# First stages and prompt attention in one block, with three kinds of transfers in other queues or in two parts

## The chip, the cores and the metric

The kernel runs on one core of a Trainium2 chip. It is one launch; the metric is the device time of that launch in microseconds, as a median over several executions. Five engines work side by side: TensorE (PE; PEld is its weight load), VectorE (DVE), ScalarE (ACT), GpSimd (POOL) and SyncE (SP). SP only issues transfers and waits. Transfers run on 16 DMA engines. SP's transfers are in queue q1, ACT's in q10, GpSimd's in q0 (its descriptors are made by software).

## The reference, cut to what matters

One layer of a streaming encoder: 1024 prompt rows and 8 x 16 sample rows, 1024 wide, all float32.

```
h = rmsnorm(x); z = h @ w_in                  # columns q_a k_a v_a q_b k_b v_b g_b gate_a gate_b
A = softmax(q_a k_a^T / 8 + bias) v_a         # chunk band: own 64 rows and 512 before; 8 heads of 64
B = retention(rope(q_b), rope(k_b), v_b)      # 4 heads, state 128 x 256 each, chunkwise
x += (sigmoid(gate_a) * (A @ w_proj_a) + sigmoid(gate_b) * (norm(B) * silu(g_b) @ w_proj_b)) @ w_out
x += moe(rmsnorm(x))                          # 4 groups of 8 experts, top 1 group, top 2 in it
x += (p @ w_ple_proj) * sigmoid(rmsnorm(x) @ w_ple_gate)
y = rmsnorm(x)
```

It also returns the keys and values, the retention state after the prompt and the updated states of the 8 samples (`state_s`: 8 of 512 KB).

## The kernel before, in words

The rows are 9 tiles of 128 (8 of the prompt, 1 with all samples). A float32 product is made of three fast products (`split_product`, lines 161 to 163): high by high, high by low, low by high.

Stage a (in `stage_ab`) makes q, k and v of branch A for each tile and stores the split input rows to `hx_scratch`, q to `qz_scratch`, k to `kT_scratch` and v to `v_all`. It also writes the skewed bias table `bias_skew_scratch`. Stage b makes the retention of the 8 prompt tiles. `retain_samples` (lines 949 to 1145) makes that of the sample tile: its outputs (normalised by `rows_normed`, which needs a power made by GpSimd at line 1065) and its 8 new states in 4 rounds (L1102), the even four first.

From there on PE's gaps are filled by a guest, class `Hosted`: the columns g_b, gate_a and gate_b of z, in 54 units (6 column panels by 9 tiles) of 8 slabs of 3 matmuls each. Unit u needs its input tile `hx` (1024 KB, `load_rows`, L913), and SP may issue that only when unit u-2 is done, as there are two buffers. ACT evicts each unit (L923) and SP stores 256 KB of z (L918). Units 0 to 5 run inside `retain_samples` (`LEAD` = 48 slabs), the others inside `stage_c`, in an order written out by hand: 12 slabs for the first pairs of heads, then 10. A new panel of w_in (2048 KB) is needed every 9 units; panel 1 is loaded by `H.load(sp, 1)` (L893) onto the space of the even states, and its high half is written by ACT (L902) onto the space of the odd states.

`retain_samples` ends with SP's waits for stores. Then the block ends: all engines meet in a barrier. `stage_c` begins in a second block, with SP adding the starting credits of all its counters (`s.credit`, `e.credit`), and PE waits for `kv_in` before the attention of tile 0. Each engine runs its own instructions strictly in order, and so does each issue of a transfer on the engine that makes it. In the sample part SP's order is: `kT` and `vA` (2304 KB each, L1017 and L1018), q of tile 0, then for each unit the next `hx`, the z store, after unit 1 the 8 bias loads (L1033), after unit 3 the row store (L1037) and four even state stores (L990), and at unit 5 the panel load, two odd state stores and the load for unit 7. ACT issues the other two odd stores.

Of the kernel before, what the change touches and what calls it, by code (L numbers as in the profile page):

```python
# [12 lines left out]
P = 128  # L13
# [338 lines left out]
def stage_ab(c):  # L352
# [83 lines left out]
    with nc.Block() as block:  # L436
        @block.gpsimd
        def _(pool):
            s.credit(pool)
            pool.wait_ge(ident_in, 32)  # L440

            def tile(t, b, ahead):
                pool.wait_ge(*ms_ready(t))
                nc.gpsimd.tensor_tensor(rstd[:, t:t + 1], ms[:, b:b + 1], c.half[:, 0:1], ALU.pow).then_inc(*rstd_ready.inc)
                pool.wait_ge(*k_out(t - 2))
                pool.wait_ge(*v_out(t - 2))
                nc.gpsimd.tensor_tensor(row_rstd[:, b:b + 1], ms[:, b:b + 1], c.half[:, 0:1], ALU.pow).then_inc(*rstd_ready.inc)
            tile(0, 0, True)
            r.credit(pool)
            for t in range(1, NT):  # L450
                tile(t, t % 2, True)

        @block.sync
        def _(sp):
            def load(t, b):
                if not (isinstance(t, int) and t == 0):
                    sp.wait_ge(*hT_ready(t - 2))
                sp.dma_start(xT[:, b].rearrange("p k n -> p (k n)"), row(c.i["xT_all"], t)).then_inc(*xT_in.inc(b))
                if not (isinstance(t, int) and t == 0):
                    sp.wait_ge(*ssq_ready(t - 2))  # L460
                sp.dma_start(x[:, b, :], row(c.i["x_all"], t)).then_inc(*x_in.inc(b))

            load(0, 0)
            sp.dma_start(c.half, c.const("halfneg")).then_inc(ident_in, 16)
            sp.dma_start(c.ident, c.const("ident")).then_inc(ident_in, 16)

            def load_weights(n):
                sp.dma_start(w[:, n, :].rearrange("p (k m) -> p k m", k=4),
                             slabs(c.i["w_in"][0], CQA + n // 2 * WA, CQA + (n // 2 + 1) * WA)[:, 4 * (n % 2):4 * (n % 2) + 4, :]).then_inc(w_in[n], 16)

            def load_gain(g, name, sem):
                sp.dma_start(g, c.i[name][0].rearrange("(k p) -> p k", p=P), allow_slow_non_contiguous=True).then_inc(sem, 16)

            load_weights(0)
            load_gain(c.g_mix, "norm_mix_g", mix_in)
            for n in range(1, 6):
                load_weights(n)
            load(1, 1)
            sp.dma_start(table, c.i["rel_reversed"]).then_inc(table_in, 16)
            load_gain(c.g_ple, "norm_ple_g", c.consts_in)  # L480
            load_gain(c.g_ret, "ret_norm_g", c.consts_in)
            load_panel(sp, 0)
            load_panel(sp, 1)

            def tile(t, b, ahead):
                last = isinstance(t, int) and t == NT - 1
                if ahead:
                    load(t + 2, b)
                sp.wait_ge(*lo_ready(t))
                sp.dma_start(row(c.hx, t), c.high(hx[:, b]).rearrange("p a k n -> p (a k n)")).then_inc(*hx_stored.inc(b))  # L490
                if last:
                    sp.wait_ge(*proj_done(t, 1))
                    load_panel(sp, 2)
                    load_hx(sp, 0, 0)
                    load_hx(sp, 1, 1)
                sp.wait_ge(*k_out(t))
                sp.dma_start(row(c.o["k_all"], t), k[:, b, :]).then_inc(*k_stored.inc(b))
                if last:
                    sp.wait_ge(*proj_done(t, 2))
                    load_rot(sp, 0, 0)  # L500
                    load_rot(sp, 1, 1)
                    sp.dma_start(decay, c.const("decay_p")).then_inc(tables_in, 16)
                    sp.dma_start(qdec, c.const("qdec_p")).then_inc(tables_in, 16)
                    sp.dma_start(kdec, c.const("kdec_p")).then_inc(tables_in, 16)
                    sp.wait_ge(*proj_done(t, 3))
                    load_panel(sp, 3)
                sp.wait_ge(*v_out(t))
                sp.dma_start(row(c.o["v_all"], t), vs[:, b, :]).then_inc(*v_stored.inc(b))
                sp.wait_ge(*qz_ready(t))
                sp.dma_start(row(c.qz, t), qz[:, b].rearrange("p h n -> p (h n)")).then_inc(*qz_stored.inc(b))  # L510
                sp.wait_ge(*kT_out(t))
                sp.dma_start(c.kT_kept[:, :, ds(t * P, P)], kT[:, b]).then_inc(*kT_stored.inc(b))
            in_pairs(sp, NT, tile, peel=3)

        @block.scalar
        def _(act):
            def square(t, b):
                act.wait_ge(*x_in(t, b))
                act.wait_ge(*ms_ready(t - 2))
                nc.scalar.activation(x[:, b, :], x[:, b, :], ACT.Square, accum_out=ssq[:, b:b + 1]).then_inc(*ssq_ready.inc)  # L520

            def hi(t, b):
                act.wait_ge(*proj_done(t - 2))
                act.wait_ge(*hx_stored(t - 2, b))
                for h in range(2):
                    act.wait_ge(*hT_ready(t, h + 1))
                    nc.scalar.activation(c.exact(hx[:, b, 0, 4 * h:4 * h + 4]), hT[:, b, 4 * h:4 * h + 4], ACT.Copy).then_inc(*hi_ready.inc)

            def weights_hi(ns):
                for n in ns:  # L530
                    act.wait_ge(w_in[n], 16)
                    nc.scalar.activation(c.exact(w_hi[:, n]), w[:, n], ACT.Copy).then_inc(w_hi_ready, 1)

            def tile(t, b, ahead):
                if ahead or t == NT - 2:
                    square(t + 1, 1 - b)
                act.wait_ge(*proj_done(t, 1))
                act.wait_ge(*qT_done(t - 1))
                act.wait_ge(*rstd_ready(t))
                nc.scalar.activation(q, ps[:, 2, :], ACT.Copy, scale=row_rstd[:, b:b + 1]).then_inc(*q_out.inc)  # L540
                act.wait_ge(*proj_done(t, 2))
                act.wait_ge(*k_stored(t - 2, b))
                nc.scalar.activation(k[:, b, :], ps[:, 3, :], ACT.Copy, scale=row_rstd[:, b:b + 1]).then_inc(*k_out.inc)
                if ahead or t == NT - 2:
                    hi(t + 1, 1 - b)
                if isinstance(t, int) and t == NT - 3:
                    act.wait_ge(skew_stored, 16)
                    panel_hi(act, 0)
                if isinstance(t, int) and t == NT - 1:
                    act.wait_ge(*hT_ready(t))  # L550
                    panel_hi(act, 1)
            hi(0, 0)
            weights_hi([0])
            square(0, 0)
            weights_hi(range(1, 6))
            far = BAND - 1
            act.wait_ge(table_in, 16)
            nc.scalar.activation(skewed[:, 0:far], table[:, 0:1].to_broadcast([HA, far]), ACT.Copy).then_inc(skewed_done, 1)
            nc.scalar.activation(skewed[:, far:SKEW], table, ACT.Copy).then_inc(skewed_done, 1)
            act.wait_ge(skewed_done, 2)  # L560
            act.dma_start(c.skew, skewed.unsqueeze(1).to_broadcast([HA, DEC_S, SKEW])).then_inc(skew_stored, 16)
            in_pairs(act, NT, tile, peel=3)

        @block.vector
        def _(dve):
            def gained(t, b):
                if isinstance(t, int) and t == 0:
                    dve.wait_ge(mix_in, 16)
                dve.wait_ge(*xT_in(t, b))
                dve.wait_ge(*lo_ready(t - 2))  # L570
                for h in range(2):
                    nc.vector.tensor_tensor(hT[:, b, 4 * h:4 * h + 4, :], xT[:, b, 4 * h:4 * h + 4, :],
                                            gain(c.g_mix, 4 * h, 4 * h + 4), ALU.mult).then_inc(*hT_ready.inc)

            def mean_square(t, b):
                dve.wait_ge(*ssq_ready(t))
                dve.wait_ge(*rstd_ready(t - 2))
                nc.vector.tensor_scalar(ms[:, b:b + 1], ssq[:, b:b + 1], 1.0 / D, EPS, ALU.mult, ALU.add).then_inc(*ms_ready.inc)
# [567 lines left out]


SCALE = HDA ** -0.5


def stage_c(c, block):

# [2002 lines left out]
```

## Time and profile before

| | |
|---|---|
| runs (3) | 1954.08, 1958.93, 1961.63 us; median 1958.93 |
| profiled execution | 1956.78 us, of it span 1955.0 us |
| PE busy | 1859.5 us, 95% of the span |
| DVE, ACT, POOL busy | 1124.5, 841.2, 199.1 us |
| stage a and b, samples | 0 to about 483 us |
| prompt attention (`stage_c`) | from 489.96 us |

The busy shares are means over stages with different limits. PE is the engine with nearly no idle time, so what counts is where PE waits and at which clock it runs. The page's slices of 49 us are too coarse for that; the timeline of single instructions is used.

### The profile page before, as it was taken

The page shows a single profiled execution, that of the slowest core. Times are in us where ns is not written, and L with a number is a line of the kernel's source. Part 1 is how long each engine was busy: PE and PEld are TensorE (multiplying, and loading weights), DVE is VectorE, ACT ScalarE, POOL GpSimd, SP SyncE. Part 2 cuts the span into 40 slices and gives each one's busy share as a digit, 9 for nine tenths or more (in the row PEclk, how much of TensorE's full clock was granted, in tenths as well). Part 3 has the DMA queues.
Part 4 walks back from the last instruction along what each step waited for, and adds up shares of the span by engine and source line. Part 5 has one row for each costly group of instructions (what it writes and reads, how often), then busy time and mean ns, then how long its engine had stood idle before and what let it go on. Part 6 is the DMA issues. An engine that isn't in the chain of part 4 may idle for free. (4 is left out here: it accounts for less than half of the span.)

```text
span 1955.0 us, 26441 instructions
## 1 busy us (share of the span) xinstructions
PE 1859.5 (95%) x9542; PEld 1520.6 (78%) x9542; DVE 1124.5 (58%) x1389; ACT 841.2 (43%) x1026; POOL 199.1 (10%) x235
## 2 busy tenths in 40 slices
PE   6999999998999999988999997899999999999598
PEld 5888888875777777766888886788888888888486
DVE  5344333343333454435445435698989898888674
ACT  4123000010343444434222213587778877877442
POOL 1000111120000000001222001100000000000220
PEclk9999999999999999999999998899999999999799
DMA  9656111179879756595334427599999999998761
GB/s 346 229 179 244 60 70 47 57 274 330 291 241 335 268 197 212 168 361 205 112 145 147 177 110 317 221 383 400 400 392 397 399 399 396 397 404 333 253 200 76
DMA packets 122271, 497.32 MB, mean 254 GB/s; under 512 B 17872, under 2 KB 33752, under 8 KB 99416
## 3 DMA queue, kind: packets, MB, share of 16 engines
q1 hardware_dynamic: 111360, 469.24, 64.7%
q0 software_dynamic: 7200, 18.88, 2.8%
q10 hardware_dynamic: 3640, 8.26, 1.1%
q8 instruction: 44, 0.72, 0.2%
q14 instruction: 27, 0.22, 0.0%
HBM read 411.53 MB, written 92.14 MB: 258 GB/s over the span
## 5 line engine op out<-in xcount | busy, mean ns | idle before, releaser
L2673 DVE TENSOR_TENSOR expert_w_rounded<-arena,expert_w_rounded 128x2048 fp32r<-128x2048 f32 x126 | 283.0, 2289 | 31.0 <-ACT expert_w_rounded L2608 28.9
L162 PE MATMUL psum<-expert_w_rounded,expert_x_rounded 128*128 128x512 f32 x640 | 250.0, 391 | 0.0
L2608 ACT ACTIVATE expert_w_rounded<-arena 128x2048 fp32r<-128x2048 f32 x126 | 233.9, 1911 | 0.0
L161 PE MATMUL psum<-expert_w_rounded,expert_x_rounded 128*128 128x512 f32 x504 | 202.1, 401 | 0.0
L163 PE MATMUL psum<-expert_w_rounded,expert_x_rounded 128*128 128x512 f32 x504 | 197.0, 391 | 0.0
L161 PE MATMUL psum<-host_w_rounded,host_x_rounded 128*128 128x512 f32 x432 | 177.2, 410 | 11.7 <-DMA host_x_rounded<-hx_scratch 6.1
L162 PE MATMUL psum<-host_w_rounded,host_x_rounded 128*128 128x512 f32 x432 | 170.8, 395 | 0.0
L163 PE MATMUL psum<-host_w_rounded,host_x_rounded 128*128 128x512 f32 x432 | 170.6, 395 | 0.0
L162 PEld LDWEIGHTS psum<-expert_w_rounded,expert_x_rounded 128*128 128x128 f32 x640 | 120.9, 189 | 23.4
L1333 DVE SCALAR_TENSOR_TENSOR arena<-psum,arena 128x640 f32<-128x640 f32 (+4 forms) x64 | 41.8, 653 | 168.8 <-PE psum L1502 168.8
L2608 ACT ACTIVATE first_gate_rounded<-arena 128x2048 fp32r<-128x2048 f32 x64 | 119.1, 1918 | 1.6 <-DMA arena<-w_down_e 1.6
L161 PE MATMUL psum<-b_w_rounded,b_x_rounded 128*128 128x512 f32 x288 | 115.1, 400 | 0.0
L163 PE MATMUL psum<-b_w_rounded,b_x_rounded 128*128 128x512 f32 x288 | 112.2, 390 | 0.0
L162 PE MATMUL psum<-b_w_rounded,b_x_rounded 128*128 128x512 f32 x288 | 112.2, 389 | 0.0
L163 PEld LDWEIGHTS psum<-expert_w_rounded,expert_x_rounded 128*128 128x128 f32 x504 | 94.6, 188 | 20.5
L692 ACT ACTIVATE arena<-psum,arena 128x512 f32<-128x512 f32 x18 | 12.4, 689 | 224.9 <-PE psum L163 224.9
L161 PEld LDWEIGHTS psum<-expert_w_rounded,expert_x_rounded 128*128 128x128 f32 x504 | 95.2, 189 | 17.7
L161 PE MATMUL psum<-first_gate_rounded,expert_x_rounded 128*128 128x512 f32 x264 | 104.4, 396 | 4.3 <-DVE expert_x_rounded L2679 4.3
L161 PEld LDWEIGHTS psum<-host_w_rounded,host_x_rounded 128*128 128x128 f32 x432 | 82.8, 192 | 32.1 <-DMA host_x_rounded<-hx_scratch 8.7
L163 PE MATMUL psum<-first_gate_rounded,expert_x_rounded 128*128 128x512 f32 x264 | 103.9, 394 | 0.0
L161 PE MATMUL psum<-a_w_rounded,a_x_rounded 128*128 128x512 f32 x216 | 86.0, 398 | 16.7 <-DVE a_w_rounded L591 16.7
L163 PEld LDWEIGHTS psum<-host_w_rounded,host_x_rounded 128*128 128x128 f32 x432 | 82.6, 191 | 18.2
(321 smaller groups left out, 3835.9 us busy)
## 6 DMA issues: line engine op xcount, KB each, us to landing
arena<-w_gate_e SPq DMA_DIRECT2D x32, 2048.0 KB, 14.2
arena<-w_up_e SPq DMA_DIRECT2D x32, 2048.0 KB, 14.9
arena<-w_down_e SPq DMA_DIRECT2D x32, 2048.0 KB, 13.7
host_x_rounded<-hx_scratch SPq DMA_DIRECT2D x54, 1024.0 KB, 5.5
y_scratch<-arena SPq DMA_DIRECT2D x49, 512.0 KB, 11.6
z_scratch<-arena SPq DMA_DIRECT2D x54, 256.0 KB, 5.7
arena<-w_in SPq DMA_DIRECT2D x6, 2048.0 KB, 11.8
arena<-x_all SPq DMA_DIRECT2D x18, 512.0 KB, 5.7
```

The lines of the kernel that those rows point to most:

```text
L161: nc.tensor.matmul(out, x_hi, w_hi, start=first, stop=False)
L162: nc.tensor.matmul(out, x_hi, w_lo, start=False, stop=False)
L163: return nc.tensor.matmul(out, x_lo, w_hi, start=False, stop=last)
L692: nc.scalar.activation(v[:, b, h * BANK:(h + 1) * BANK], ps[:, 2 + h, :], ACT.Copy, scale=row_rstd[:, b:b + 1]).then_inc(*bv_out.inc)
L1333: nc.vector.scalar_tensor_tensor(two(S[:, h % 2, 0:n]), s_halves(h, n // 2), SCALE, two(c.bias[:, h, NKB * P - n:]), ALU.mult, ALU.add).th ...
L2608: nc.scalar.activation(c.exact(his[0 if last_down(n, e) else n][:, half, :]), halves[b][n][:, half, :], ACT.Copy).then_inc(*w_hi_ready[n].inc)
L2673: nc.vector.tensor_tensor(c.exact(raw), raw, c.high(his[0 if last_down(n, e) else n][:, half, :]), ALU.subtract).then_inc(*w_lo_ready[n].inc)
```

## The change

The two blocks are one: `stage_ab(c, block)` is called inside the block of the attention, and the end and the beginning of a block between them go, with their barrier. What the barrier ordered is ordered by semaphores: PE waits for `sums_out` (all new states written), SP for the row stores, GpSimd for the bias before it uses its space. GpSimd adds the credits of `stage_c`, after its last work in the sample part. GpSimd also issues the 8 bias loads, before the power of line 1065, the four even state stores behind that power, and the four odd ones in `stage_c`. The keys and values of tiles 0 to 3 are loaded where all were, those of tiles 4 to 8 by SP at the start of `stage_c`. Freeing the semaphores of the past stages gets two waits ahead of it. The body of `stage_ab` is moved out by one level; those lines are left out here, and nothing else in them is changed.

```diff
-def stage_ab(c):
+def stage_ab(c, block):
...
         for stored_ in kv_stored:
             sp.wait_ge(*stored_(NT - 1, 0))
             sp.wait_ge(*stored_(NT - 2, 1))
-        sp.dma_start(c.kT, c.kT_kept).then_inc(c.kv_in, 16)
-        sp.dma_start(c.vA, c.o["v_all"].rearrange("t p n -> p t n")).then_inc(c.kv_in, 16)
+        load_kv(c, sp, 0, EARLY)
         sp.dma_start(c.qz_tiles[:, 0].rearrange("p h n -> p (h n)"), row(c.qz, 0)).then_inc(*c.qz_in.inc(0))
 
         for u in range(LEAD // KD):
             if u == LEAD // KD - 1:
                 sp.wait_ge(even_stored, 16 * DEC_B // 2)
                 H.load(sp, 1)
-                states(sp, 1, (0, 1))
             H.load_rows(sp, u + 2)
             if u < LEAD // KD - 1:
                 H.store(sp, u)
-            if u == 1:
-                sp.wait_ge(b["state_stored"], 16)
-                sp.wait_ge(*b["kd_ready"](last))
-                for q in range(DEC_B):
-                    sp.dma_start(c.bias[q:P:DEC_B], bass.AP(tensor=c.skew.tensor, offset=P - 1 - q, ap=[
-                        [SKEW - DEC_B, DEC_S], [DEC_S * SKEW, HA], [1, NKB * P]])).then_inc(bias_in, 16)
             if u == 3:
                 sp.wait_ge(*rb_ready(last))
-                sp.dma_start(row(c.rb, NT - 1), rb.rearrange("p h n -> p (h n)")).then_inc(stored, 16)
-                states(sp, 0, range(4))
-        sp.wait_ge(*b["rb_stored"](6, 0))
+                sp.dma_start(row(c.rb, NT - 1), rb.rearrange("p h n -> p (h n)")).then_inc(*b["rb_stored"].inc(0))
+        sp.wait_ge(*b["rb_stored"](8, 0))
         sp.wait_ge(*b["rb_stored"](7, 1))
         sp.wait_ge(c.consts_in, 32)
-        c.b2_stored = (stored, 16 * (DEC_B // 2 + 1))
+        c.b2_stored = (stored, 16 * DEC_B // 2)
...
         for u in range(LEAD // KD):
             H.evict(act, u)
-            if u == LEAD // KD - 2:
-                states(act, 1, (2, 3))
...
+        pool.wait_ge(b["state_stored"], 16)
+        pool.wait_ge(*b["kd_ready"](last))
+        pool.wait_ge(*rb_ready(PT - 1))
+        for q in range(DEC_B):
+            pool.dma_start(c.bias[q:P:DEC_B], bass.AP(tensor=c.skew.tensor, offset=P - 1 - q, ap=[
+                [SKEW - DEC_B, DEC_S], [DEC_S * SKEW, HA], [1, NKB * P]])).then_inc(bias_in, 16)
         pool.wait_ge(*ms_ready(last))
         nc.gpsimd.tensor_tensor(rstd, ms, c.half[:, 0:HB], ALU.pow).then_inc(*rstd_ready.inc)
+        states(pool, 0, range(4))
         pool.wait_ge(bias_in, 16 * (P // DEC_S))
         nc.gpsimd.memset(c.bias[0:64, :, 576:], NEG).then_inc(c.bias_ready, 1)
         pool.wait_ge(c.bias_ready, 1)
         nc.gpsimd.memset(c.bias[64:P, :, 0:64], NEG).then_inc(c.bias_ready, 1)
+        c.sums_done, c.sums_out = st_done(0), st_out(0)
+        c.odd_states = lambda eng: states(eng, 1, range(4))
...
+EARLY = 4
+
+
+def load_kv(c, eng, t0, t1):
+
+    eng.dma_start(c.kT[:, :, t0 * P:t1 * P], c.kT_kept[:, :, t0 * P:t1 * P]).then_inc(c.kv_in, 16)
+    eng.dma_start(c.vA[:, t0:t1], c.o["v_all"][t0:t1].rearrange("t p n -> p t n")).then_inc(c.kv_in, 16)
...
     @block.sync
     def _(sp):
-        s.credit(sp)
-        e.credit(sp)
-
...
         H.store(sp, LEAD // KD - 1)
         load_q(1)
+        load_kv(c, sp, EARLY, NT)
...
     @block.gpsimd
     def _(pool):
+        s.credit(pool)
+        e.credit(pool)
+        pool.wait_ge(c.bias_ready, 2)
         nc.gpsimd.memset(zeros, 0.0).then_inc(zeroed, 1)
+        c.odd_states(pool)
+        pool.wait_ge(*c.sums_done)
         nc.gpsimd.memset(cv[:, :, 2, :], 0.0).then_inc(values_padded, 1)
+        pool.wait_ge(*p_ready(0, 1))
+        pool.wait_ge(*qz_in(1, 1))
         give_back(c, *past)
         F.ungated(pool)
...
     @block.tensor
     def _(pe):
         pe.wait_ge(c.kv_in, 32)
+        pe.wait_ge(*c.sums_out)
...
             k0, w = (t - (nb - 1)) * P, nb * P // 2
+            if f == 0 and t == EARLY:
+                pe.wait_ge(c.kv_in, 64)
...
-    stage_ab(c)
     with nc.Block() as block:
+        stage_ab(c, block)
         stage_c(c, block)
         stage_merge(c, block)
         stage_d(c, block)
```

## Rows read from the trace of the kernel before

**Rows 1.** The page, part 1: engine, busy us, share of span, count.

```profile
PE 1859.5 (95%) x9542; PEld 1520.6 (78%) x9542; DVE 1124.5 (58%) x1389; ACT 841.2 (43%) x1026; POOL 199.1 (10%) x235
```

**Rows 2.** Timeline of PE at the seam: start, us, engine, line, tiles, [idle before].

```profile
489.96 1.12 PE L1502 MATMUL psum<-arena 64*128 64x64 f32 x8 [6.67 <-SPq L62]
491.01 0.79 PE L161 MATMUL psum<-host_w_rounded,host_x_rounded 128*128 128x512 f32 x1
...
496.64 0.39 PE L162 MATMUL psum<-host_w_rounded,host_x_rounded 128*128 128x512 f32 x1
496.87 0.40 PE L163 MATMUL psum<-host_w_rounded,host_x_rounded 128*128 128x512 f32 x1
```

**Rows 3.** Timeline of SP's queue around the seam.

```profile
477.87 0.35 SPq L913 DMA_DIRECT2D host_x_rounded<-hx_scratch  x1
479.55 0.39 SPq L893 DMA_DIRECT2D arena<-w_in  x1
479.98 5.63 SPq L990 DMA_DIRECT2D state_s<-arena  x2
485.66 3.40 SPq L913 DMA_DIRECT2D host_x_rounded<-hx_scratch  x1
491.94 0.34 SPq L918 DMA_DIRECT2D z_scratch<-arena  x1
499.35 0.34 SPq L913 DMA_DIRECT2D host_x_rounded<-hx_scratch  x1
505.78 0.33 SPq L913 DMA_DIRECT2D host_x_rounded<-hx_scratch  x1
```

**Rows 4.** Timeline of PE, 466 to 473 us, and 597 us.

```profile
469.23 0.79 PE L161 MATMUL psum<-host_w_rounded,host_x_rounded 128*128 128x512 f32 x1 [2.95 <-DMA host_x_rounded<-hx_scratch]
...
472.74 0.39 PE L163 MATMUL psum<-host_w_rounded,host_x_rounded 128*128 128x512 f32 x1
...
597.07 0.50 PE L161 MATMUL psum<-host_w_rounded,host_x_rounded 128*128 128x512 f32 x1 [1.70 <-DMA host_x_rounded<-hx_scratch]
```

**Rows 5.** Stages of 3 us: busy PE, PEld, DVE, ACT, POOL, clock, DMA share, GB/s.

```profile
459.00:462.00 3.00, 3.00 (x26) 2.18 (x24) 2.03 (x7) 0.00 (x0) 0.00 (x0) 1.00 1.06 206
480.00:483.00 3.00, 3.00 (x15) 2.39 (x13) 0.00 (x0) 0.00 (x0) 0.00 (x0) 1.00 0.95 303
486.00:489.00 3.00, 0.00 (x0) 0.00 (x0) 0.00 (x0) 0.00 (x0) 0.00 (x0) 0.55 1.06 401
492.00:495.00 3.00, 3.00 (x8) 2.31 (x7) 1.17 (x5) 0.78 (x4) 0.00 (x0) 0.50 1.11 400
498.00:501.00 3.00, 3.00 (x15) 2.47 (x14) 0.00 (x0) 0.69 (x1) 0.00 (x0) 1.00 0.51 133
```

**Rows 6.** DMA issues at 485 to 486 us: KB each, us to landing.

```profile
host_x_rounded<-hx_scratch SPq DMA_DIRECT2D x1, 1024.0 KB, 12.6
```

**Rows 7.** DMA issues at 431 to 432, 499 to 500, 446 to 452, 457 us.

```profile
arena<-qz_scratch SPq DMA_DIRECT2D x1, 512.0 KB, 16.5
host_x_rounded<-hx_scratch SPq DMA_DIRECT2D x1, 1024.0 KB, 5.2
arena<-bias_skew_scratch SPq DMA_DIRECT2D x8, 320.0 KB, 11.6
host_x_rounded<-hx_scratch SPq DMA_DIRECT2D x1, 1024.0 KB, 12.0
```

**Rows 8.** Timeline of POOL and DVE in the sample part.

```profile
431.01 2.27 POOL L1062 TENSOR_TENSOR arena<-arena 128x512 f32<-128x512 f32 x2 [3.52 <-DMA arena<-consts]
453.14 1.01 POOL L1065 TENSOR_TENSOR arena<-arena 128x4 f32<-128x4 f32 x1 [19.86 <-DVE arena L343]
462.32 2.74 DVE L1102 SCALAR_TENSOR_TENSOR arena<-arena,psum 128x256 f32<-128x256 f32 x8 [1.29 <-PE psum L1141]
474.96 2.73 DVE L1102 SCALAR_TENSOR_TENSOR arena<-arena,psum 128x256 f32<-128x256 f32 x8 [5.87 <-PE psum L1141]
```

**Rows 9.** Timeline of POOL late in the kernel: transfers that GpSimd issues.

```profile
1240.48 1.04 POOL L2594 DMA_INDIRECT arena<-xn_scratch,arena  x1 [0.88 <-POOL arena L2591]
1825.29 0.95 POOL L2933 DMA_INDIRECT arena<-y_scratch,arena  x1 [0.30 <-issue]
```

**Rows 10.** Timeline of ACT at the first eviction and split after the seam.

```profile
505.79 0.69 ACT L923 ACTIVATE arena<-psum,arena 128x512 f32<-128x512 f32 x1 [1.35 <-PE psum L163]
506.37 4.27 ACT L902 ACTIVATE host_w_rounded<-arena 128x512 fp32r<-128x512 f32 x8
```

More of the change, by code:

```diff
@@ new lines, in _, with tile @@
+    @block.gpsimd
+    def _(pool):
+        s.credit(pool)
+        pool.wait_ge(ident_in, 32)
+        def tile(t, b, ahead):
+            pool.wait_ge(*ms_ready(t))
+            nc.gpsimd.tensor_tensor(rstd[:, t:t + 1], ms[:, b:b + 1], c.half[:, 0:1], ALU.pow).then_inc(*rstd_ready.inc)
+            pool.wait_ge(*k_out(t - 2))
+            pool.wait_ge(*v_out(t - 2))
+            nc.gpsimd.tensor_tensor(row_rstd[:, b:b + 1], ms[:, b:b + 1], c.half[:, 0:1], ALU.pow).then_inc(*rstd_ready.inc)
+        tile(0, 0, True)
+        r.credit(pool)
+        for t in range(1, NT):
+            tile(t, t % 2, True)
@@ new lines, in _, with project, tile @@
+    @block.tensor
+    def _(pe):
+        pe.wait_ge(ident_in, 32)
+        def project(t, b, n):
+            if n == 0:
+                pe.wait_ge(*lo_ready(t))
+            pe.wait_ge(*(q_out, k_out, v_out)[n](t - 1))
+            for kk in range(KD):
+                piece, cols = 2 * n + kk // 4, slice(kk % 4 * WA, (kk % 4 + 1) * WA)
+                if isinstance(t, int) and t == 0 and kk % 4 == 0:
+                    pe.wait_ge(w_lo_ready, piece + 1)
+                last = split_product(nc, ps[:, 2 + n, :], c.exact(hx[:, b, 0, kk]), c.exact(hx[:, b, 1, kk]),
+                                     c.exact(w_hi[:, piece, cols]), c.exact(w[:, piece, cols]), kk == 0, kk == KD - 1)
+            last.then_inc(*proj_done.inc)
+        def tile(t, b, ahead):
+            project(t, b, 0)
+            project(t, b, 1)
+            project(t, b, 2)
+            for src, ready, out, done, bank in ((q, q_out, qz_ready, qT_done, 5), (k[:, b, :], k_out, kT_out, kT_done, 6)):
+                pe.wait_ge(*ready(t))
+                pe.wait_ge(*out(t - 1))
+                for f in range(FA):
+                    last = nc.tensor.transpose(ps[:, bank, f * P:(f + 1) * P], src[:, f * P:(f + 1) * P], c.ident)
+                last.then_inc(*done.inc)
+        tile(0, 0, True)
+        with pe.Fori(0, PT // 2 - 1) as i:
+            for b in range(2):
+                tile(i * 2 + (1 + b), 1 - b, True)
+        for t in range(NT - 2, NT):
+            tile(t, t % 2, False)
@@ new lines, in stage_ab, with _, load @@
+    c.rounded("b_w2", *(panel[:, half] for panel in (p_lo[2], p_hi[2], p_lo[3], p_hi[3]) for half in range(2)))
+    @block.sync
+    def _(sp):
+        def load(t, b):
+            sp.wait_ge(*bproj_done(t - 2))
+            load_hx(sp, t, b)
+            sp.wait_ge(*k_read(t - 2))
+            load_rot(sp, t, b)
+        with sp.Fori(0, 3) as i:
+            for b in range(2):
+                t = i * 2 + (1 + b)
+                load(t + 1, b)
+                store_rows(sp, t - 1, b)
+        load(8, 0)
+        store_rows(sp, 6, 0)
@@ new lines, in _, with tile @@
+    @block.scalar
+    def _(act):
+        act.wait_ge(*proj_done(NT - 1, 2))
+        panel_hi(act, 2)
+        act.wait_ge(*lo_ready(NT - 1))
+        act.wait_ge(*qz_stored(NT - 1, 0))
+        act.wait_ge(*qz_stored(NT - 2, 1))
+        panel_hi(act, 3)
+        def tile(t, b):
+            for h in range(2):
+                act.wait_ge(*bproj_done(t, 3 + h))
+                act.wait_ge(*st_done(t - 2))
+                act.wait_ge(*rs_ready(t))
+                nc.scalar.activation(v[:, b, h * BANK:(h + 1) * BANK], ps[:, 2 + h, :], ACT.Copy, scale=row_rstd[:, b:b + 1]).then_inc(*bv_out.inc)
+        tile(0, 0)
+        with act.Fori(0, PT // 2 - 1) as i:
+            for b in range(2):
+                tile(i * 2 + (1 + b), 1 - b)
+        tile(NT - 2, 1)
+        tile(NT - 1, 0)
```

705 lines of the change are left out of this document (313 added, 392 removed).

## The prediction

> **What bounds the kernel now.** I read the page first: PE is busy 95% of the span, DVE 58% [rows 1]. So a change pays only where PE idles or runs at the lower clock. The timeline of PE shows one such place at the seam of the two blocks: PE ends its last guest matmul at 483.3 us and starts the attention at 489.96, after 6.67 us idle, released by SP [rows 2]. The timeline of SP says why SP came last to the barrier: it issues the panel load at 479.55, two odd state stores for 5.63 us, and then the load for unit 7 for 3.40 us, to 489.06 [rows 3]. One issue costs 0.33 us when nothing is in its way, so SP is held up by its full queue. The stall costs more than its idle time: from 491.01 to 496.64 PE starts 13 guest matmuls, 0.433 us apart, at the 1.2 GHz level (granted clock 0.50) [rows 5], where they are some 0.228 us apart later (496.64 to 496.87, at 2.4 GHz) [rows 2]. That is 13 x 0.205 = 2.7 us, and some 0.4 us on the 8 small matmuls ahead of them. The seam costs 6.7 + 2.7 + 0.4 = 9.8 us.
>
> One more stall lies in reach: at 469.23 PE had waited 2.95 us for unit 4's input tile, and then started 9 matmuls in 3.51 us instead of 2.05 [rows 4], 4.4 us together. That tile was issued at 457.2 and took 12.0 us to land, with the 8 bias loads (median 11.6 us) ahead of it; where the queue is empty a tile takes 5.2 us [rows 7]. The bias loads are bad for the DMA engines: they are 2.6 MB, and the stage where they run alone shows share 1.06 at 206 GB/s; large transfers reach 400 GB/s at the same share [rows 5]. So they take some 12.5 us of all 16 engines.
>
> The third view is the one that decides. From 483 to 498 us the DMA engines are full (1.06 and 1.11 at 400 GB/s), while PE stands still or is slow; only at 498 to 501 are they free (0.51, 133 GB/s) [rows 5]. Unit 7's tile landed 12.6 us after its issue at 485.66 [rows 3, 6], at 498.3, and unit 6 ended at 499.35: the barrier's stall hid that transfer, with 1 us to spare.
>
> **The change part by part.**
>
> The barrier: its 6.67 us and the 3.1 us at the lower clock go, if nothing else is late at 483. What PE needs there: all new states written (477.7, the end of the last round that starts at 474.96) [rows 8], the early keys and values, the first q tile (before, landed 16.5 us after 431 [rows 7]; now with less ahead of it), and the credits from GpSimd.
>
> Bias loads in GpSimd's queue: GpSimd is through with its products at 433.3 and must make the power at 453.1 [rows 8]. It has 19.9 us for 8 issues. The trace of before has no plain transfer issued by GpSimd. The nearest rows are its indirect ones, 0.95 to 1.04 us each, 1.25 us with the idle time between two [rows 9]; these move 128 rows, and a bias load has 128 pieces too. From below I take SP's 0.33 us, from above 1.25 us doubled: 3 to 20 us for eight. I take 8 x 1.25 = 10 us: hidden behind the idle time. The loads start 13 us earlier, so they finish by about 457, when unit 4's tile is issued; it lands at 463, before its use at 466.3. That saves the 4.4 us, and unit 5 ends at 483.3 - 4.4 = 478.9.
>
> State stores in GpSimd's queue: a store has 512 pieces of 1 KB, and no row shows what GpSimd takes for that. From below 0.33 us as before; from above 4 times 1.04 us = 4.2 us, if the price goes by pieces. I take 1.25 us, the row nearest. The even ones then are issued from 463 to 468; the space for panel 1 is free when unit 4 is done (473.4), so the panel load goes out at about 474, not held up. Then come two small memsets (1.1 us), and the credits, which cost SP under 2 us between the end of the barrier (about 489.96) and its z store at 491.94 [rows 2, 3]; GpSimd is ready by 473. The odd stores follow at 473 to 478, 2 MB in parallel with SP's queue. The extra waits on GpSimd hold up only the freeing of semaphores and a memset for values used much later: nothing.
>
> Keys and values in two parts: no byte less, but 2560 KB move from about 430 to 480. Their user is tile 4, over 50 us later, so PE doesn't wait for them. What waits is behind them in the queue: the tile of unit 8.
>
> Now the sum of the bytes, since transfers in one queue land in turn. Ahead of and with unit 7's tile go: unit 6's tile 1024, z 256, panel 2048, odd stores 2048, itself 1024 = 6400 KB = 6.55 MB, from 473.5 on. At 400 GB/s that is 16.4 us, with 1.5 us for the start: it lands at 491.5. (Before, the same bytes took from 477.87 to 498.3, 20.4 us, part of it at 303 GB/s [rows 5].) Without any wait unit 6 would end at 499.35 - 4.4 - 9.8 = 485.2. So PE waits about 6 us, of the 6.67 that went. A stall of 2.95 us was followed by the lower clock, one of 1.70 us by the full one (0.50 us, then 0.40 us matmuls) [rows 4]; I count 1.5 us for it. Unit 7 ends at 491.5 + 6.4 (499.35 to 505.78) [rows 3] + 1.5 = 499.4.
>
> Unit 8's tile can be issued only at unit 6's end, behind z 256, q 512, the late keys and values 2560 and z 256: with itself 4608 KB more, 11.27 MB since 473.5. At 400 GB/s: 28.2 + 1.5 us, so it lands at 503.2. PE waits 3.8 us more and again runs slow for 1.5 us. Unit 8 starts at 503.2 and is through the slow part as if it had started at 504.7; before it was 505.8. So of 14.2 us some 13 go back into two new waits. From 510 on nothing of this is left: the load on the DMA engines is lower. With 420 GB/s, the best stages, it would be 1.4 us more. The sum is a gain of 1 to 2.5 us; I take 2. Against the profiled execution, 1956.8 (span 1955.0 and 1.8 around it), that is 1955; against the median of 1958.93, which stands 2.1 us above it, 1957. I predict 1957.
>
> The Trainium skill bears on this (DMA: Bandwidth & Descriptors, section "Issuing engines are not separate DMA queues"): transfers from different engines run on the same 16 DMA engines, and issuing from several saves only the sequencer's time. By that rule the third queue gives back SP's 5.63 us of issue and no bandwidth, which is the sum above; were GpSimd's queue a path of its own, unit 7's tile would come 5 us earlier. The stages at share 1.06 with more than one queue at work agree [rows 5].
>
> **The rivals.**
>
> A. The gain stays: 14 us, 1945. For it: both stalls are plain, and every engine is free. It needs the tiles of units 7 and 8 in time, so either the odd stores yield to SP's queue or the transfers overlap better than 400 GB/s. If the stores yield wholly, unit 7's tile comes at 486.5 and unit 8's at 498: a half gain of about 6 us, 1953. Against it: the full stages in rows 5. Chance 17% for more than 9.8 us, 15% for 4 to 9.8 us.
>
> B. Slower: GpSimd's price goes by pieces, 4.2 us a store. Then the even stores take from 463 to 480, the credits come at 483, PE waits there 4 us at the seam instead of none; the odd stores go out from 484 to 501 and land at 510. ACT may not split panel 1 before that (before, at 506.37, 4.27 us for 8 slabs) [rows 10], and it does the attention's work behind it in order; PE stands until about 515 where before unit 9 began at 511, and runs slow after it. Gives 6 to 12 us slower: 1968. It decides from about 2.7 us a store on. For it: the number of pieces. Against it: the indirect transfers hold their 1 us with a table of rows to read. Chance 8%.
>
> C. The change doesn't do what it says: another engine holds the seam, for instance the credits or unit 6's tile (issued 473.5, lands 6.4 us later at 479.9, against 479.6). A stall of 1 to 3 us there leaves the end as it is, as the bytes decide: 1957 to 1960. Chance 15%.
>
> **How the numbers follow.** The forecast (gain 0 to 4 us) has 45%, C 15%, half gain 15%, A 17%, B 8%. A measurement of this kernel tells about 0.5% from no change, 9.8 us. So faster than 1949.1: 0.18; slower than 1968.7: 0.07; within: 0.75. The range takes in A from its middle on and C, and most of B is left out: 1946 to 1964. The forecast's own range is 1954 to 1960.
>
> **What would show it.** Right: PE's idle at the first attention matmul under 1 us, at about 480; no wait at 469; a new wait "<-DMA host_x_rounded<-hx_scratch" of some 6 us before unit 7 and one of some 4 us before unit 8, each with the clock at 0.5 behind it; landing times of these two tiles of 12 us and more (before 12.6 and 5.2); DMA share about 1 up to 503. Wrong: those tiles landing in under 8 us (then A), GpSimd's issue of a state store over 2.7 us (then B), or a wait of ACT before L902.

## The result, and the profile after

The changed kernel takes 1967.31 us in the median of 12 runs (1960.86 to 1974.94); the kernel before, 12 runs beside it, takes 1959.66 us. The ratio is 1.0037 with a 95% interval of 1.0026 to 1.0048: **7.2 us slower**. Forecast were 1957 us with a range of 1946 to 1964, so the time lies outside, on the other side. The difference is under 0.5%, but the interval excludes a ratio of 1.

The profiled execution took 1967.31 us (span 1965.5), against 1956.8 (span 1955.0) before. Part 1 of the page shows no engine with other work: PE has the 1859 us of [rows 1], GpSimd 11 us more, which are the transfers it now issues.

```profile
PE 1858.5 (95%) x9542; PEld 1519.7 (77%) x9542; DVE 1124.6 (57%) x1389; ACT 841.2 (43%) x1026; POOL 210.2 (11%) x251
```

So the 10.5 us of span are idle time of PE. Two long stages of PE, of the kernel before (first fence) and after (second), columns as in [rows 5]: from 430 to 520 us PE is busy for 78.85 us before and 67.48 us after, so idle for 11.2 and 22.5 us, which puts the loss there. From 430 to 484 the DMA engines moved less (237 against 337 GB/s, share 0.82 against 1.02), from 484 to 520 they made up for two thirds of it. Each trace has 9542 matmuls, so the two can be laid side by side matmul by matmul: the changed kernel is 0.9 us late from 50 to 450 us, 13.4 us late at 515, and 10.5 us late at the end. The stretch costs 12.5 us; the 2.9 us that come back far behind it are less than executions of one kernel differ by, and nothing here ascribes them to the change.

```profile
430.00:484.00 54.00, 48.80 (x288) 35.61 (x288) 21.71 (x52) 4.91 (x7) 4.32 (x5) 0.94 1.02 337
484.00:520.00 36.00, 30.04 (x137) 24.16 (x138) 10.79 (x32) 10.95 (x29) 1.85 (x2) 0.86 0.80 279
```

```profile
430.00:484.00 54.00, 42.82 (x259) 30.91 (x260) 21.38 (x49) 4.49 (x5) 13.45 (x19) 0.87 0.82 237
484.00:520.00 36.00, 24.66 (x102) 19.00 (x101) 7.96 (x25) 8.62 (x21) 3.51 (x5) 0.86 1.01 382
```

Where PE waits, by its timeline after:

```profile
461.06 0.80 PE L161 MATMUL psum<-host_w_rounded,host_x_rounded 128*128 128x512 f32 x1 [8.70 <-DMA host_x_rounded<-hx_scratch]
...
490.76 0.66 PE L1514 MATMUL psum<-arena 64*128 64x64 f32 x8
495.59 0.79 PE L161 MATMUL psum<-host_w_rounded,host_x_rounded 128*128 128x512 f32 x1 [4.16 <-DMA host_x_rounded<-hx_scratch]
...
507.85 0.80 PE L161 MATMUL psum<-host_w_rounded,host_x_rounded 128*128 128x512 f32 x1 [4.26 <-DMA host_x_rounded<-hx_scratch]
...
518.86 0.50 PE L161 MATMUL psum<-host_w_rounded,host_x_rounded 128*128 128x512 f32 x1 [2.92 <-DMA host_x_rounded<-hx_scratch]
```

The seam is clean: the first attention matmuls (L1514) start at 490.76 with no wait, where [rows 2] had 6.67 us, and the 2.95 us before unit 4 [rows 4] are gone too. In their place stand 8.70 us before unit 2 and 4.16, 4.26 and 2.92 us before units 6, 7 and 8: 20.0 us for 9.6. The wait before unit 2 alone is nearly as long as the two that went. Its tile is issued at 440.63, as early as ever (439.76 before), and lands 20.4 us later; before, it took 10.3 us. SP's and GpSimd's queues, and that issue with its KB and us to landing:

```profile
440.63 0.33 SPq L912 DMA_DIRECT2D host_x_rounded<-hx_scratch  x1
...
485.43 0.34 SPq L912 DMA_DIRECT2D host_x_rounded<-hx_scratch  x1
486.15 1.04 SPq L917 DMA_DIRECT2D z_scratch<-arena  x1
488.58 0.39 SPq L892 DMA_DIRECT2D arena<-w_in  x1
490.87 4.18 SPq L912 DMA_DIRECT2D host_x_rounded<-hx_scratch  x1
```

```profile
434.18 4.46 POOL L1056 DMA_DIRECT2D arena<-bias_skew_scratch  x8
454.01 1.04 POOL L1059 TENSOR_TENSOR arena<-arena 128x4 f32<-128x4 f32 x1 [15.37 <-DVE arena L343]
475.51 3.06 POOL L989 DMA_DIRECT2D state_s<-arena  x4 [20.46 <-DVE arena L1099]
...
481.70 0.96 POOL L1324 MEMSET arena<- 128x1024 f32 x1 [2.02 <-issue]
483.56 2.98 POOL L989 DMA_DIRECT2D state_s<-arena  x4 [0.90 <-DVE arena L1099]
```

```profile
host_x_rounded<-hx_scratch SPq DMA_DIRECT2D x1, 1024.0 KB, 20.4
```

The queues show what the tile shared the engines with. From 441 to 452 us (packets, MB, share of the 16 engines) GpSimd's bias loads, q0, took as much of their time as everything in SP's queue, q1:

```profile
q1 hardware_dynamic: 307, 1.45, 52.8%
q0 software_dynamic: 327, 1.34, 48.9%
```

The stages of 3 us show the rate. From 441 to 456 the share is full while they move 225 to 276 GB/s; before, this stretch up to 450 ran at 393 to 419. Then PE is idle, at the lower clock behind it, and by 465 to 468 the DMA engines have nothing to do: capacity is lost on both sides.

```profile
441.00:444.00 3.00, 3.00 (x15) 2.49 (x14) 0.00 (x0) 0.32 (x1) 0.00 (x0) 1.00 1.04 254
444.00:447.00 3.00, 3.00 (x23) 2.13 (x26) 0.00 (x0) 0.69 (x1) 0.00 (x0) 1.00 1.02 226
...
453.00:456.00 3.00, 0.00 (x0) 0.00 (x0) 1.65 (x9) 0.00 (x0) 1.04 (x1) 1.00 1.10 225
...
462.00:465.00 3.00, 3.00 (x8) 2.32 (x7) 0.00 (x0) 0.00 (x0) 0.00 (x0) 0.50 0.13 51
465.00:468.00 3.00, 3.00 (x12) 2.34 (x11) 0.00 (x0) 0.00 (x0) 0.00 (x0) 0.77 0.00 0
```

### The profile page after: what moved, and what is told of

Read it like the earlier page. It is cut to its first block and busy times, and to the rows that moved or that the text cites. A ratio compares the mean times of both kernels' runs of the same rounds, so it can differ in the third digit from the quotient of the medians.

```text
span 1965.5 us, 26434 instructions
## 1 busy us (share of the span) xinstructions
PE 1858.5 (95%) x9542; PEld 1519.7 (77%) x9542; DVE 1124.6 (57%) x1389; ACT 841.2 (43%) x1026; POOL 210.2 (11%) x251
## 5 line engine op out<-in xcount | busy, mean ns | idle before, releaser
L163 PEld LDWEIGHTS psum<-expert_w_rounded,expert_x_rounded 128*128 128x128 f32 x504 | 94.7, 188 | 20.4
L691 ACT ACTIVATE arena<-psum,arena 128x512 f32<-128x512 f32 x18 | 12.4, 688 | 225.0 <-PE psum L163 225.0
```

Source lines behind the costliest of these rows:

```text
L163: return nc.tensor.matmul(out, x_lo, w_hi, start=False, stop=last)
L691: nc.scalar.activation(v[:, b, h * BANK:(h + 1) * BANK], ps[:, 2 + h, :], ACT.Copy, scale=row_rstd[:, b:b + 1]).then_inc(*bv_out.inc)
```

## The experiments

Three studies, each kernel timed against the kernel before on the same chip (medians of before 1960.93, 1960.35 and 1962.30 us). Where two kernels of the change are compared, it is by their ratios to before.

**Bias loads back in SP's queue.** The changed kernel with one part undone; the waits ahead of the loads (for their table and their space) move with them:

```diff
 # stage: SP, u == 1, behind the z store
+    for q in range(DEC_B):
+        sp.dma_start(c.bias[q:P:DEC_B], ...)
 # stage: GpSimd, ahead of the power
-    for q in range(DEC_B):
-        pool.dma_start(c.bias[q:P:DEC_B], ...)
```

> The changed kernel, with the 8 bias loads back in SP's queue behind unit 1's z store. Theory 1 (the early bias loads in GpSimd's queue keep unit 2's tile from landing): the wait of 8.70 us before unit 2 goes with some 2.8 us at the lower clock behind it; unit 4's tile comes late again as in the kernel before (about 3 us and 1.5 us of clock). Sum 7 us faster than the changed kernel, about 1960. Theory 2 (what was lost was lost behind the seam, by the late keys and values and the odd stores): the end moves by under 2 us; a wait before unit 2 stays, since the early keys and values are ahead of it. Both: the three waits before units 6, 7 and 8 (4.16, 4.26, 2.92 us) stay about as they are.

Measured: 1960.33 us, ratio 1.0001 [0.9986, 1.0016]. The wait before unit 2 is gone, and a part of unit 4's is back; these remain, before units 4, 6, 7 and 8:

```profile
468.63 0.50 PE L161 MATMUL psum<-host_w_rounded,host_x_rounded 128*128 128x512 f32 x1 [1.53 <-DMA host_x_rounded<-hx_scratch]
485.17 0.80 PE L161 MATMUL psum<-host_w_rounded,host_x_rounded 128*128 128x512 f32 x1 [3.47 <-DMA host_x_rounded<-hx_scratch]
496.46 0.50 PE L161 MATMUL psum<-host_w_rounded,host_x_rounded 128*128 128x512 f32 x1 [3.00 <-DMA host_x_rounded<-hx_scratch]
507.49 0.61 PE L161 MATMUL psum<-host_w_rounded,host_x_rounded 128*128 128x512 f32 x1 [2.70 <-DMA host_x_rounded<-hx_scratch]
```

The place of the bias loads is worth 1.0037 - 1.0001, some 7 us, give or take 4: the whole loss. The rest of the change is worth nothing within 3 us, as its gain goes into the waits before units 6, 7 and 8.

**Keys and values whole again,** in the changed kernel:

```diff
-        load_kv(c, sp, 0, EARLY)
+        load_kv(c, sp, 0, NT)
 ...
-        load_kv(c, sp, EARLY, NT)
 ...
-            if f == 0 and t == EARLY:
-                pe.wait_ge(c.kv_in, 64)
```

> The changed kernel, with all keys and values loaded at once at 430 us and none at the start of the attention. Theory 2: 2.6 MB less behind the seam at 400 GB/s, so unit 8's tile lands 6.5 us earlier, its wait of 2.92 us goes, and that of unit 7 stays; 3 to 5 us faster than the changed kernel. Theory 1: the same 2.6 MB now stand ahead of unit 2's tile beside the bias loads; its wait grows from 8.7 to 12 to 15 us, and what is won behind the seam is lost there: within 3 us of the changed kernel, or slower.

Measured: 1971.33 us, 1.0066 [1.0045, 1.0088]; PE waits 10.63 us before unit 2, then 4.67 and 4.05, and the wait before unit 8 is gone. So the split did its part: it takes bytes from ahead of unit 2's tile and puts them ahead of unit 8's.

**Bias loads by GpSimd, alone,** in the kernel before: the edit of the first experiment the other way round, and no barrier removed.

> The kernel before with one part of the change alone: the 8 bias loads issued by GpSimd ahead of its power. Theory 1: a wait before unit 2 of 9 us or more (keys and values are whole here, so 2.6 MB more stand ahead of the tile), with the clock some 12 us and more; unit 4's wait of 2.95 us goes (4.4 us back). Sum 7 to 14 us slower than before, 1966 to 1973. Theory 2: the bias loads cost nothing where they are; unit 4's wait goes and it is 4 us faster.

Measured: 1973.48 us, 1.0068 [1.005, 1.0085], 13 us slower than before and more than the whole change. PE's timeline, and SP's:

```profile
464.89 0.80 PE L161 MATMUL psum<-host_w_rounded,host_x_rounded 128*128 128x512 f32 x1 [12.33 <-DMA host_x_rounded<-hx_scratch]
504.75 1.12 PE L1502 MATMUL psum<-arena 64*128 64x64 f32 x8 [9.86 <-SPq L62]
```

```profile
432.02 7.56 SPq L1019 DMA_DIRECT2D arena<-qz_scratch  x1
440.83 2.06 SPq L913 DMA_DIRECT2D host_x_rounded<-hx_scratch  x1
442.93 3.42 SPq L918 DMA_DIRECT2D z_scratch<-arena  x1
446.39 5.18 SPq L913 DMA_DIRECT2D host_x_rounded<-hx_scratch  x1
```

The second queue doesn't relieve SP: SP's queue drains more slowly beside it, so SP is now held up in plain tile loads and a z store as well (2.06, 3.42 and 5.18 us; before, the same three took 0.33 to 0.34 us, and the q load 5.73 us instead of 7.56).

**The bias by four transfers instead of eight,** in the changed kernel, the same 2.6 MB in as many pieces. Each transfer fills every fourth partition instead of every eighth; for that the table in DRAM holds 32 copies of its rows instead of 16.

```diff
-        self.skew = scratch("bias_skew_scratch", (HA, DEC_S, SKEW))
+        self.skew = scratch("bias_skew_scratch", (HA, 32, SKEW))
 ...
-        for q in range(DEC_B):
-            pool.dma_start(c.bias[q:P:DEC_B], bass.AP(tensor=c.skew.tensor, offset=P - 1 - q, ap=[
-                [SKEW - DEC_B, DEC_S], [DEC_S * SKEW, HA], [1, NKB * P]])).then_inc(bias_in, 16)
+        for q in range(4):
+            pool.dma_start(c.bias[q:P:4], bass.AP(tensor=c.skew.tensor, offset=P - 1 - q, ap=[
+                [SKEW - 4, 32], [32 * SKEW, HA], [1, NKB * P]])).then_inc(bias_in, 16)
 ...
```

> The changed kernel with the bias loaded by 4 transfers of 32 partitions (every 4th) in place of 8 of 16 partitions (every 8th); the scratch table has 32 copies of a row for it in place of 16 (0.4 MB more are stored early). The bytes of the bias, the size of its pieces (2560 B) and their source addresses within a row are the same. Theory P (the partitions that one transfer reaches set its rate: every 8th partition reaches half of what the DMA engines can write to, so 206 GB/s): the stage goes at near 400 GB/s, the bias costs 6.5 us of the DMA engines instead of 12.5, unit 2's wait falls from 8.7 to 2 to 4 us, and the kernel is 5 to 9 us faster than the changed one. Rival S (the source, overlapping unaligned rows of one small table, sets the rate): the rate stays at 206 to 230 GB/s and the wait at 8 us or more; same time as the changed kernel.

Measured: 1962.87 us, 1.0007 [0.9995, 1.002]. The same stretch in stages of 3 us:

```profile
447.00:450.00 3.00, 3.00 (x15) 2.48 (x14) 0.00 (x0) 0.69 (x1) 0.00 (x0) 1.00 1.03 401
450.00:453.00 3.00, 3.00 (x17) 2.22 (x19) 0.00 (x0) 0.51 (x1) 0.00 (x0) 1.00 1.03 408
```

401 to 412 GB/s from 444 to 456 instead of 225 to 276 at the same share, and no wait before unit 2. So the size of the pieces isn't what makes the transfer slow. The set of partitions is what the edit was made for; with it the number of transfers was halved and the table got more copies, and no run separates the three. The kernel reached the sample part 5 us late, though. PE has these waits early on, which the kernel before hasn't; the larger table is stored ahead of them, and with half of it stored later (next kernel) they are gone.

```profile
55.56 1.15 PE L651 MATMUL psum<-arena 128*128 128x128 f32 x8 [1.12 <-ACT arena L539]
58.17 0.80 PE L161 MATMUL psum<-a_w_rounded,a_x_rounded 128*128 128x512 f32 x1 [1.46 <-DVE a_x_rounded L585]
```

**The same, the table stored in two halves,** the second later in stage a. Every later kernel with the fast bias has this too.

```diff
+            if isinstance(t, int) and t == NT - 3:
+                act.dma_start(c.skew[:, DEC_S:], ...).then_inc(skew_stored, 16)
 ...
-        act.dma_start(c.skew, ...)
+        act.dma_start(c.skew[:, 0:DEC_S], ...)
```

> The changed kernel with the bias in 4 transfers of 32 partitions, as in the last study, but the second half of the enlarged table is stored by ACT at stage a's tile 6, not at the start, where it kept input tiles waiting (PE reached the sample part 5 us late). Theory 1 with theory P: unit 2's tile is in time, no wait of 8.70 us, and nothing is lost early; waits of about 5, 4.6 and 1.9 us before units 6, 7 and 8 as in the last study. Some 9 to 10 us faster than the changed kernel, 1957 to 1959, within 3 us of the kernel before. Rival: the wait before unit 2 was the smaller part, and the rest (single block, credits on GpSimd) costs the 7 us: then 1962 or more.

Measured: 1960.81 us, 1.0004 [0.9993, 1.0015]. No wait before unit 2 or 4, no late start; 4.93 us before unit 6, 4.18 before unit 7, 2.71 before unit 8. A miss in size: fast transfers are worth what the bias in SP's queue is worth (1.0001), and no more. The DMA engines stand idle from 456 to 459 us (share 0.00), while the late keys and values wait for the seam.

**And keys and values whole** (edit as in the second experiment):

> As f1, with all keys and values loaded at 430 us. With the fast bias the DMA engines were idle for 9 us at 457 to 466 in the last study, so 2.6 MB (6.5 us at 400 GB/s) fit there. Volume theory: unit 8's wait goes, unit 7's shrinks or stays (panel and odd stores are ahead of it), unit 2's stays at 0 to 4 us; 2 to 5 us faster than f1, 1953 to 1956. Rival (each wait is replaced by the next, as the tile of a unit is issued only when the one two before it is done): no change against f1.

Measured: 1964.28 us, 1.0015 [1.0003, 1.0027]. A miss: 4.19 us before unit 2 are back, 4.95 and 4.09 before units 6 and 7. 2.6 MB more ahead of unit 2's tile cost more than the idle stretch gives.

**The fast bias in the kernel before,** SP issuing the four transfers:

> The kernel before, with barrier and all queues as they were, and only the bias in 4 transfers of 32 partitions from SP. Volume theory: unit 4's wait of 2.95 us with its 1.5 us at the lower clock goes, and the seam stays at 6.7 + 3.1: 3 to 5 us faster than before, 1955 to 1957. If SP's issues at the seam also come earlier, the stall there stays since SP waits for PE's own progress. Rival: the wait moves to the seam, no gain.

Measured: 1957.75 us, 0.9981 [0.9967, 0.9995], 3.7 us faster. The 2.95 us before unit 4 are gone, but in the profile the wait at the barrier is longer for it. The second line is the stage in which the bias loads run alone:

```profile
489.82 1.12 PE L1504 MATMUL psum<-arena 64*128 64x64 f32 x8 [9.76 <-SPq L62]
456.00:459.00 3.00, 3.00 (x24) 2.28 (x25) 1.44 (x4) 0.45 (x1) 0.00 (x0) 1.00 1.04 402
```

Matmul by matmul this profile is 4.3 us ahead of the kernel before behind unit 4, and 2.3 us ahead behind the seam: 3.1 us of the gain go into the longer wait; the slow stretch behind unit 4's wait is gone, and the one at the seam is shorter.

**Another order of the eight transfers,** in the changed kernel:

```diff
-        for q in range(DEC_B):
+        for q in (0, 4, 1, 5, 2, 6, 3, 7):
```

> The changed kernel with its 8 bias loads of 16 partitions in the order 0, 4, 1, 5, 2, 6, 3, 7. If two transfers in a row that reach different partitions overlap inside the DMA engines, the rate goes towards 400 GB/s and unit 2's wait falls to about 4 us or less; if each transfer runs by itself, the rate stays at 225 to 275 GB/s and the wait at 8 us or more.

Measured: 1965.95 us, 1.003 [1.0015, 1.0045], 235 to 312 GB/s, and 4.50 us before unit 2. The wait before unit 2 is half as long, but by the time of the kernel the order isn't told from the changed kernel's (1.0037), and the rate stays far below 401 to 412 GB/s: alternating two sets of partitions does much less than letting one transfer reach both.

**The barrier removed, alone:** the kernel before in one block, the credits on GpSimd, and the semaphores of the change in the barrier's place; bias, stores, keys and values as before. Cut to the main lines:

```diff
-def stage_ab(c):
+def stage_ab(c, block):
-    with nc.Block() as block:
 ...
 @block.sync
-        s.credit(sp)
-        e.credit(sp)
 @block.gpsimd
+        s.credit(pool)
+        e.credit(pool)
```

> One part of the change alone: one block without the barrier (credits from GpSimd), with bias loads, state stores and keys and values in the queues and at the places of the kernel before. Volume theory (the DMA engines are full from 480 to 498, so the barrier's 6.67 us hide tiles that would be waited for): unit 4's wait of 2.95 us stays, the seam's 6.67 goes, and waits before units 6 and 7 of together 4 to 8 us, with the clock low behind them, come in its place; within 3 us of the kernel before. Rival (the barrier is a cost of its own): 7 to 10 us faster, 1951 to 1953.

Measured: 1958.80 us, 0.999 [0.9974, 1.0005] (1953.69 to 1968.03). The profile is that of the fastest of these runs. PE, and SP's queue:

```profile
500.57 0.80 PE L161 MATMUL psum<-host_w_rounded,host_x_rounded 128*128 128x512 f32 x1 [8.01 <-DMA host_x_rounded<-hx_scratch]
```

```profile
482.04 6.09 SPq L989 DMA_DIRECT2D state_s<-arena  x2
488.17 3.40 SPq L912 DMA_DIRECT2D host_x_rounded<-hx_scratch  x1
```

Unit 4's wait stays, at 3.36 us. This is the plainest answer to where the barrier's gain went: 6.67 us at the seam turn into 8.01 us before unit 7, whose tile is issued at 488.17 behind the panel and the odd stores and lands 12.4 us later.

**Keys and values in the idle stretch.** The fast bias, and the late part issued behind unit 1's z store:

```diff
+            if u == 1:
+                load_kv(c, sp, EARLY, NT)
 ...
-        load_kv(c, sp, EARLY, NT)
```

> As f1 (fast bias), with the keys and values of tiles 4 to 8 issued behind unit 1's z store, at 447 us, where the DMA engines were to fall idle at 454, and not at the start of the attention. Volume theory: no wait before units 2 and 4 (or under 1.5 us), unit 8's wait of 2.71 us goes and unit 7's shrinks; 3 to 5 us faster than f1, 1955 to 1957. Rival (each wait hands on to the next whatever the volume): as f1, 1960.

Measured: 1958.52 us, 0.9978 [0.9966, 0.9991]. The wait before unit 8 is gone, 4.64 and 4.76 us before units 6 and 7 stay. Against 1.0004 for the same kernel with the load at the seam this is 5 us, as expected, with intervals that don't meet.

**And unit 7's tile ahead of panel 1:**

```diff
+            H.load_rows(sp, u + 2)
             if u == LEAD // KD - 1:
                 sp.wait_ge(even_stored, 16 * DEC_B // 2)
                 H.load(sp, 1)
-            H.load_rows(sp, u + 2)
```

> As g2, with unit 7's tile issued ahead of panel 1 (2 MB) in place of behind it. Volume theory: unit 7's tile lands 5 us earlier, its wait goes; the panel lands 5 us later, which ACT's split at about 500 still has time for; unit 8's wait stays away. 2 to 5 us faster than g2. Rival: the panel is then late, ACT and PE wait for it before unit 9, no gain.

Measured: 1955.58 us, 0.9964 [0.995, 0.9978], **7 us faster than before**, the lowest ratio of all, though the interval meets those of the kernels next to it. The wait before unit 7 is gone. Left are one before unit 6 and one before unit 8, which was to stay away: the panel now stands ahead of unit 8's tile.

```profile
484.75 0.80 PE L161 MATMUL psum<-host_w_rounded,host_x_rounded 128*128 128x512 f32 x1 [4.33 <-DMA host_x_rounded<-hx_scratch]
501.65 0.50 PE L161 MATMUL psum<-host_w_rounded,host_x_rounded 128*128 128x512 f32 x1 [1.93 <-DMA host_x_rounded<-hx_scratch]
```

**The state stores back on SP and ACT,** in the kernel with the keys and values in the idle stretch: `states(sp, 0, range(4))`, `states(sp, 1, (0, 1))` and `states(act, 1, (2, 3))` where they stood, GpSimd's taken out.

> As g2, with the state stores back in SP's and ACT's queues at the places of the kernel before. If GpSimd's own queue lets the odd stores in beside unit 6's tile (round robin), the wait of 4.9 us before unit 6 goes with this, but SP's blocked issue comes back and unit 7's tile is issued later and waits longer: same sum as g2 within 2 us. Rival (the software queue itself is the cost): 4 us or more faster than g2.

Measured: 1957.63 us, 0.9983 [0.9971, 0.9995], against 0.9978 with GpSimd's: no difference, as expected. Waits of 5.45 and 3.58 us before units 6 and 7: the one before unit 6 didn't go, so it doesn't come from GpSimd's own queue letting the odd stores in. For the state stores, GpSimd's queue neither helps nor harms.

## Why the prediction was wrong

**The step that failed** is that of the bias loads: "hidden behind the idle time. The loads start 13 us earlier, so they finish by about 457, when unit 4's tile is issued". That sentence priced the issues on GpSimd, whose time is free, and followed the transfers only as far as the one tile that had suffered from them before. The stretch of 12.5 us in which they fill all 16 engines at half the usual rate, which the prediction had itself read from [rows 5], was given no price in the new place. Moved 13 us ahead, they no longer ran behind unit 2's tile but beside it. Unit 2's tile was issued at 440.63 and needed at 452.4; it came at 461. The wait is 8.70 us, and some 2.7 us more go at the 1.2 GHz level (granted clock 0.50 from 461.06, on average 0.77 in 465 to 468, so for about 5.3 us). These 11.4 us are more than the 9.8 us of the seam, and four fifths of the 14.2 us of seam and unit 4 together. The waits behind the seam take the rest and more: 11.3 us idle, and 3.9 us at the 1.2 GHz level behind units 6 and 7 (0.50 and 0.58 from 495 to 501, 0.56 and 0.87 from 507 to 513). In sum 26.6 us are paid for the 14.2 us won, which makes the 12.5 us of the stretch. That the place of the bias loads is the cause is shown from both sides: put back, they give 7 us (first experiment); moved alone, they cost 13 us (third).

**A smaller miss** stands in the same sum: unit 6's tile was taken to land as PE needs it (479.9 against 479.6), and rival C let it cost 1 to 3 us without moving the end. The kernel in which the bias loads do no harm and unit 4's wait is gone, the fast bias, is the test of the forecast without its failed step: 1.0004, not the 2 us faster of the forecast. There unit 6's tile is issued at 474.55 and PE waits 4.93 us for it, with 4.18 and 2.71 us before units 7 and 8 as well: 11.8 us, where 9.8 had been forecast.

The step would have been caught by asking of every moved transfer which tiles are in flight in its new place, not only which are free of it in its old one. No rival had it: B was a price of GpSimd's issue, C a late releaser at the seam or unit 6's tile.

**What held, by its own steps.**
- The barrier: PE's idle time at the seam went entirely (forecast: under 1 us).
- Unit 4's wait went, though the changed kernel doesn't show that the earlier loads did it: unit 4's tile was issued at 469.32, after unit 2's delay, when the DMA engines had run empty. That faster loads do it is shown by the fast bias.
- GpSimd's prices: 4.46 us for eight bias loads (forecast 10, bounds 3 to 20); 3.06 us and 2.98 us for four stores, 0.75 us each (forecast 1.25, bounds 0.33 to 4.2). Rival B, from 2.7 us on, is refuted: ACT's first split after the seam follows its eviction without a wait.
- The bytes decide what comes after the seam. Forecast were 6 us before unit 7 and 3.8 before unit 8, 9.8 in all, and 3 us of lower clock; measured 4.16, 4.26 and 2.92 before units 6, 7 and 8, 11.3 in all, and 3.9 us of lower clock. Unit 7's and unit 8's tiles took 16.9 and 15.2 us to land (forecast 12 and more). Unit 6's wait was not in the sum: the even stores were to be out by 468, but the round that makes them ran late with unit 2, they were issued at 475.51, the odd ones at 483.56, and unit 6's tile, issued at 485.43 beside those, took 10.1 us to land. The same wait (3.47 to 5.45 us) stands in every kernel of one block except the one with nothing else changed (0.49), and also where SP and ACT issue the stores, so neither unit 2's delay nor GpSimd is its only cause.
- Rival A (the gain stays) is refuted by the barrier removed alone, 0.999: the 9.8 us of the seam became 8.01 us of wait and the slow matmuls behind it. In the changed kernel the tiles of units 7 and 8 did not land in under 8 us either.

The section of the Trainium skill that the prediction weighed (DMA: Bandwidth & Descriptors, "Issuing engines are not separate DMA queues") held, and said more than was made of it: the third queue brought no bandwidth, and unit 2's tile had to share it. The traces agree: 20.4 us for 1 MB beside GpSimd's transfers, 5.2 us alone [rows 7].

**What stays open:** how unit 6's wait divides between the stores and the panel; whether the barrier alone removed gains a little (the interval runs from 5 us faster to 1 us slower); how much of the 3.7 us of the fast bias in the kernel before is real, as its profile accounts for 2.3 and the interval for 1 to 6.5; whether the set of partitions or the number of transfers and the copies of the table make the bias loads fast; whether issuing unit 7's tile ahead of the panel is a gain by itself (0.9964 against 0.9978, intervals that overlap).

## What to carry to other kernels

A transfer that is moved to a free queue still takes its time from all queues: list every tile in flight in its new place with the time at which it is needed, and count the moved bytes at the rate at which they really run. Where a barrier's stall hides transfers, removing it gains nothing until the bytes behind it are taken out of the way; here that took three more edits (fast bias, late keys and values in the idle stretch, the next tile ahead of the panel), and together with the change they were worth 7 us. The fast bias alone, with the barrier kept, was measured at 3.7. Look at GB/s beside the share of busy DMA engines: a full share at half the rate is a transfer worth mending in itself.

## What the runs showed of the hardware

- A load into every eighth partition runs at 201 to 218 GB/s with the DMA engines at a share of 1.05 to 1.07 (the kernel before, and the bias loads back in SP's queue). The same bytes into every fourth partition, in pieces of the same size but by half as many transfers and from a table with twice the copies, run alone at 402 GB/s and a share of 1.04 (the fast bias in the kernel before), and at 401 to 412 GB/s with tiles among them. The Trainium skill (SBUF — State Buffer, "Door 1: The DMA port swizzle (why `[64,N]` ≈ `[32,N]`)") makes the port of a partition from its bits 2 to 4 and bit 6. By that rule partitions q, q + 8, ... share one value of bit 2 and reach 8 of the 16 ports, and q, q + 4, ... all 16. The traces agree: half the rate.
- A tile of 1 MB behind few bytes of its own queue took 20.4 us while another queue held such slow loads. Without GpSimd's loads the same tile, behind more bytes in its own queue, took 10.3 us.
- An ordinary transfer issued by GpSimd took it 0.56 us (4.46 / 8, 128 pieces of 2560 bytes) and 0.75 us (512 pieces of 1 KB). SP takes 0.33 us to issue a tile when little is under way in its queue. The 512 KB of q behind the loads of keys and values took it 5.73 us before and 0.70 us after, with 2560 KB less of them ahead, and 7.56 us beside GpSimd's bias loads (third experiment).
- The length of a wait alone doesn't tell the clock behind it. After 2.92 us (changed kernel, unit 8) and 2.71 us (fast bias, unit 8) the stages show a granted clock of 1.00; after 2.70 us (bias loads back, unit 8) 0.62, and after 3.00 us (same kernel, unit 7) 0.52. Nor does the first matmul tell it: it took 0.50 us in three of these four and 0.61 us in the other, and 0.50 us also after a wait of 4.19 us with a clock of 0.74 in its stage (keys and values whole with the fast bias).
